# Waits of a hand-written scheduler: implied ones dropped, the last one put on the operation itself

## The chip, the cores and the metric

The kernel runs on all 8 cores of one Trainium2 chip, one launch, each core on its own share of the batch with no exchange between cores. The time is that of the slowest core, in microseconds of device time; a kernel's time is the median of its runs.

## What is computed

One layer of a hybrid decoder, on 8 prompts of 2048 tokens and 128 samples of 8 tokens, width 1024. Cut to what matters:

```python
def decoder_layer(x, c, s0, lb, ...):
    mod = (jax.nn.silu(c) @ w_ada + b_ada)[:, None, :]
    sh1, sc1, g1, sh2, sc2, g2 = jnp.split(mod, 6, axis=-1)
    h = rmsnorm(x, norm_pre_mix) * (1.0 + sc1) + sh1
    z = h @ w_in
    zq, zf, zi, zg, zu, zv = jnp.split(z, ...)
    oa, s_new = hgrn2_mixer(zq, zf, zi, zg, lb, gnorm_w, s0)      # gated linear recurrence, chunks of 64
    ob, v_rows = chunk_mlp_mixer(zu, zv, ln_v_g, ln_v_b, w_spatial, b_spatial)  # gating, chunks of 128
    m = jnp.concatenate([oa, ob], axis=-1) @ w_out
    x = x + g1 * rmsnorm(m, norm_post_mix)
    h2 = rmsnorm(x, norm_pre_ffn) * (1.0 + sc2) + sh2
    f = (jax.nn.silu(h2 @ w_gate) * (h2 @ w_up)) @ w_down         # 1024 -> 2816 -> 1024
    x = x + g2 * rmsnorm(f, norm_post_ffn)
    return x, s_new, v_rows
```

The outputs are the new x of prompts and samples, the recurrent states behind them, and the normalised v rows of the last chunk.

## The kernel before

Each core takes one prompt (2048 tokens, 16 tiles of 128) and 16 samples (128 tokens, one tile). The 17 tiles are worked off in three passes of 6, 6 and 5 tiles. Ahead of them stands the setup: w_ada in 12 loads, its product with the conditioning (L366), and the broadcasts of gates and norms (L390).

A pass goes through these stages, in this order of the code: loads of the tiles and of weights; `pre_norm` (squares on ACT L459, scale on DVE L472, transposes on PE L483, scale and shift on DVE L501 and POOL L505); the product for v (L588); the gate heads, four heads times two groups of columns (`fm_matmul` L543, ACT L603 to L612, DVE L620, L622, L629, L630, POOL L615 to L633); the sigmoid gate (DVE L648); u (L804); the mixing, a loop over tiles in which `front`, `frontB`, `chainA`, `chainB`, `epi` and `epiB` of neighbouring tiles are interleaved by hand (L659 to L790); the norm of v, `ln_front`, `ln_back`, `ln_tail` (L814 to L859); the product with w_out (L923) and `post_norm_res` (ACT L900, DVE L903, L905, POOL L907, DVE L912, POOL and DVE L915); `pre_norm` again; the FFN's first part over 22 columns of 128 (`fm_matmul` for gate and up, ACT L954, DVE L956, L962) with its weights through the ring `wring` of four buffers, loaded from POOL's queue (L527); the down product (L972) and `post_norm_res` again, and the store of the tile from SP's queue.

The order on each engine is the order of the calls. What ties engines together is `Sched`. It keeps a list of closures per engine. Every buffer is a `Buf` with its last writer `lw` and its readers `rd` as tickets (semaphore, value). Each of pe, act, dve and pool has one semaphore that its operations raise by one (a matmul group only with its last matmul); DMAs go round 32 semaphores, 16 for SP and 16 for POOL.

`op` and `dma` call `_deps`, which calls `_need` for each ticket that the operation reads or overwrites. `_need` skips a ticket of PE on PE, and one whose value this engine has waited for already (`waited`); else it appends a wait at once, as an instruction of its own ahead of the operation:

```python
        w = self.waited[eng]
        if w.get(key, 0) >= val:
            return
        w[key] = val
        sem = self._sem(key)
        self.lists[eng].append(lambda e, sem=sem, val=val: e.wait_ge(sem, val))
```

So an operation that reads two tiles and overwrites a third can have three or more waits ahead of it, in the order of its `reads` and `writes`, and two waits on one semaphore where the second value is the higher. What the engine named in a ticket had itself waited for isn't considered. ACT, DVE and POOL wait for their own earlier operations as well. `dma` adds a wait for the earlier DMA on the same semaphore. `emit` appends the waits for the outputs' stores to SP.

Of the kernel before, what the change touches and what calls it, by code (L numbers as in the profile page):

```python
# [22 lines left out]
class Buf:  # L23
    __slots__ = ("name", "lw", "rd")

    def __init__(self, name):
        self.name = name
        self.lw = None
        self.rd = []


class Sched:
    ENGS = ("pe", "act", "dve", "pool", "sp")

    def __init__(self, nc, es, n_dma_sems=32):
        self.nc = nc
        self.lists = {e: [] for e in self.ENGS}
        self.sems = {}
        for e in ("pe", "act", "dve", "pool"):
            self.sems[e] = es.enter_context(nc.semaphore("s_" + e))  # L40
        self.cnt = {e: 0 for e in ("pe", "act", "dve", "pool")}
        self.dsems = [es.enter_context(nc.semaphore("s_dma%d" % i)) for i in range(n_dma_sems)]
        self.dcnt = [0] * n_dma_sems
        self.dnext = 0
        self.dnext_pool = 0
        self.waited = {e: {} for e in self.ENGS}
        self.final_waits = []

    def _sem(self, key):
        return self.sems[key] if isinstance(key, str) else self.dsems[key]  # L50

    def _need(self, eng, tk):
        if tk is None:
            return
        key, val = tk
        if key == eng:
            if eng == "pe":
                return
            if val > self.cnt[eng]:
                return  # L60
        w = self.waited[eng]
        if w.get(key, 0) >= val:
            return
        w[key] = val
        sem = self._sem(key)
        self.lists[eng].append(lambda e, sem=sem, val=val: e.wait_ge(sem, val))

    def _deps(self, eng, reads, writes):
        for b in reads:
            self._need(eng, b.lw)  # L70
        for b in writes:
            self._need(eng, b.lw)
            for t in b.rd:
                self._need(eng, t)

    def op(self, eng, fn, reads=(), writes=(), signal=True):
        self._deps(eng, reads, writes)
        if signal:
            self.cnt[eng] += 1
            tk = (eng, self.cnt[eng])  # L80
            sem = self.sems[eng]
            self.lists[eng].append(lambda e, fn=fn, sem=sem: fn(e).then_inc(sem, 1))
        else:
            tk = (eng, self.cnt[eng] + 1)
            self.lists[eng].append(lambda e, fn=fn: fn(e))
        for b in reads:
            b.rd.append(tk)
        for b in writes:
            b.lw = tk
            b.rd = []  # L90
        return tk

    def dma(self, eng, fn, reads=(), writes=(), final=False):
        self._deps(eng, reads, writes)
        half = len(self.dsems) // 2
        if eng == "pool":
            k = half + self.dnext_pool
            self.dnext_pool = (self.dnext_pool + 1) % (len(self.dsems) - half)
        else:
            k = self.dnext  # L100
            self.dnext = (self.dnext + 1) % half
        if self.dcnt[k] > 0:
            self._need(eng, (k, self.dcnt[k]))
        self.dcnt[k] += 16
        tk = (k, self.dcnt[k])
        sem = self.dsems[k]
        self.lists[eng].append(lambda e, fn=fn, sem=sem: fn(e).then_inc(sem, 16))
        for b in reads:
            b.rd.append(tk)
        for b in writes:  # L110
            b.lw = tk
            b.rd = []
        if final:
            self.final_waits.append(tk)
        return tk

    def emit(self):
        for tk in self.final_waits:
            self._need("sp", tk)
        nc = self.nc  # L120
        lists = self.lists
        with nc.Block() as block:
            @block.tensor
            def _(e):
                for f in lists["pe"]:
                    f(e)

            @block.scalar
            def _(e):
                for f in lists["act"]:  # L130
                    f(e)

            @block.vector
            def _(e):
                for f in lists["dve"]:
                    f(e)

            @block.gpsimd
            def _(e):
                for f in lists["pool"]:  # L140
                    f(e)

            @block.sync
            def _(e):
                for f in lists["sp"]:
                    f(e)
# [881 lines left out]
```

## Time and profile before

| what | us |
|---|---|
| median of 3 runs | 1550.66 |
| lowest and highest run | 1542.77, 1552.25 |
| profiled execution, slowest core (span) | 1564.6 |
| the other cores in it | 1545.8 to 1562.9 |
| PE busy | 1021.4 (65%) |
| DVE busy | 636.4 (41%) |
| POOL busy | 498.3 (32%) |
| ACT busy | 278.8 (18%) |

The profile is of one execution, on its slowest core. PE is the matrix engine (PEld its weight loads), DVE the vector engine, ACT the scalar engine, POOL the GpSimd engine, SP the engine that only issues DMAs; an engine's name with a q is its sequencer. Semaphore instructions aren't counted as busy, but they are in the trace with their times; all of them have the line of `_need`, L66. An instruction's start is written when it starts to work; a wait's row appears when the wait is over. The chain is the work that ended last, followed back from the end: at each step to what released it.

### The profile page before, as it was taken

The page shows a single profiled execution, that of the slowest core. Times are in us where ns is not written, and L with a number is a line of the kernel's source. Part 1 is how long each engine was busy: PE and PEld are TensorE (multiplying, and loading weights), DVE is VectorE, ACT ScalarE, POOL GpSimd, SP SyncE. Part 2 cuts the span into 40 slices and gives each one's busy share as a digit, 9 for nine tenths or more (in the row PEclk, how much of TensorE's full clock was granted, in tenths as well). Part 3 has the DMA queues.
Part 4 walks back from the last instruction along what each step waited for, and adds up shares of the span by engine and source line. Part 5 has one row for each costly group of instructions (what it writes and reads, how often), then busy time and mean ns, then how long its engine had stood idle before and what let it go on. Part 6 is the DMA issues. An engine that isn't in the chain of part 4 may idle for free.

```text
span 1564.6 us, 19031 instructions; the slowest of 8 cores (1545.8 to 1564.6 us)
## 1 busy us (share of the span) xinstructions
PE 1021.4 (65%) x5760; PEld 568.7 (36%) x5760; DVE 636.4 (41%) x1042; ACT 278.8 (18%) x577; POOL 498.3 (32%) x589
## 2 busy tenths in 40 slices
PE   1136767646888794666756698877456544587787
PEld 0125424413544441333522454433223421343343
DVE  0013565555433221393735533312283654532322
ACT  0003222103111111222112111111222221211111
POOL 1112443234433312343323533312343202532311
PEclk9998877578999997788577799998788556798999
DMA  9997163000699925547000299952947240099951
GB/s 174 150 158 95 14 61 35 1 1 0 54 116 129 128 60 135 94 41 68 1 0 1 24 114 127 128 82 74 182 41 68 64 131 14 0 97 108 124 77 54
DMA packets 241940, 118.28 MB, mean 76 GB/s; under 512 B 189729, under 2 KB 225697, under 8 KB 241842
## 3 DMA queue, kind: packets, MB, share of 16 engines
q0 software_dynamic: 218544, 89.67, 51.3%
q1 hardware_dynamic: 23298, 27.40, 5.4%
q8 instruction: 49, 0.80, 0.2%
q14 instruction: 49, 0.40, 0.1%
HBM read 192.81 MB, written 13.89 MB: 132 GB/s over the span
## 4 chain that ended last, share of the span: by engine, by line
PE 43%; DMA 21%; DVE 13%; issue 11%; POOL 7%; ACT 3%; DVEq 1%; POOLq 0%; ACTq 0%; SPq 0%
PE ps L543 18%; PE ps L972 10%; DMA wring<-w_gate 6%; DMA arena<-w_ada 6%; DMA wring<-w_up 3%; PE ps L814 2%; POOL aT L505 2%; PE ps L785 2%; PE ps L588 2%; PE ps L770 2%; PE ps L390 2%; DVE arena L622 2%; POOL xres L915 2%; DMA warena<-w_down 1%; DVE warena L842 1%
## 5 line engine op out<-in xcount | busy, mean ns | idle before, releaser
L543 PE MATMUL ps<-aT,wring 128*128 128x512 bf16 (+2 forms) x2880 | 495.7, 331 | 133.8 <-DMA wring<-w_gate 35.7
L543 PEld LDWEIGHTS ps<-aT,wring 128*128 128x128 bf16 x2880 | 265.9, 101 | 363.9 <-issue 207.6
L972 PE MATMUL ps<-warena,arena 128*128 128x512 bf16 x748 | 165.3, 384 | 16.5 <-DMA warena<-w_down 16.0
L956 DVE SCALAR_TENSOR_TENSOR ftmp<-ftmp,ps 128x512 f32<-128x512 f32 (+2 forms) x132 | 70.3, 533 | 223.0 <-ACT ftmp L954 221.7
L527 POOL DMA_DIRECT2D wring<-w_gate x66 | 58.6, 888 | 253.4 <-PE ps L543 253.4
L483 PE MATMUL ps<-ident,xsr 128*128 128x128 f32 x272 | 55.0, 376 | 126.3 <-DVE xsr L472 126.3
L954 ACT ACTIVATE ftmp<-ps 128x512 f32<-128x512 f32 (+2 forms) x132 | 62.4, 472 | 396.8 <-PE ps L543 373.8
L972 PEld LDWEIGHTS ps<-warena,arena 128*128 128x128 bf16 x748 | 73.7, 99 | 107.1 <-issue 21.6
L483 PEld LDWEIGHTS ps<-ident,xsr 128*128 128x128 f32 x272 | 46.8, 199 | 135.6 <-issue 135.6
L962 DVE SCALAR_TENSOR_TENSOR arena<-ftmp,ps 128x512 bf16<-128x512 f32 (+2 forms) x132 | 70.3, 533 | 46.9 <-PE ps L543 34.9
L900 ACT ACTIVATE junk<-ps 128x512 bf16<-128x512 f32 x68 | 40.6, 597 | 243.8 <-PE ps L972 161.2
L505 POOL TENSOR_TENSOR aT<-ftmp,modT 128x512 bf16<-128x512 f32 x68 | 76.1, 1133 | 24.8 <-PE ps L483 10.3
L907 POOL TENSOR_TENSOR rstd<-rstd,nhalf 128x1 f32<-128x1 f32 x34 | 18.6, 548 | 183.7 <-DVE rstd L905 183.7
L774 POOL TENSOR_TENSOR st<-st,nhalf 128x4 f32<-128x4 f32 x17 | 21.4, 1258 | 139.3 <-DVE st L772 139.3
L366 PE MATMUL ps<-scT,arena 128*128 128x17 bf16 x384 | 12.1, 175 | 78.2 <-DMA arena<-w_ada 78.2
L527 POOL DMA_DIRECT2D wring<-w_up x66 | 58.4, 885 | 12.4 <-PE ps L659 6.2
L903 DVE TENSOR_TENSOR rstd<-ssq 128x1 f32<-128x1 f32 x34 | 5.3, 157 | 138.9 <-ACT junk L900 138.9
L629 DVE RECIPROCAL arena<-arena 128x512 f32<-128x512 f32 (+2 forms) x24 | 58.1, 2420 | 3.9 <-DVE arena L622 3.6
L527 POOL DMA_DIRECT2D wring<-w_in x48 | 43.5, 909 | 44.0 <-PE ps L543 43.6
L915 POOL TENSOR_TENSOR xres<-ftmp,xres 128x512 f32<-128x512 f32 x34 | 43.1, 1267 | 36.1 <-DVE ftmp L912 36.1
L848 PE MATMUL ps<-wsT,warena 128*128 128x128 bf16 x68 | 9.7, 295 | 59.8 <-DVE warena L842 51.6
L570 POOL DMA_DIRECT2D warena<-w_down x66 | 37.6, 575 | 31.0 <-DMA warena<-w_down 21.2
(161 smaller groups left out, 1305.0 us busy)
## 6 DMA issues: line engine op xcount, KB each, us to landing
warena<-w_down POOLq DMA_DIRECT2D x66, 256.0 KB, 8.6
wring<-w_gate POOLq DMA_DIRECT2D x66, 256.0 KB, 6.3
wring<-w_up POOLq DMA_DIRECT2D x66, 256.0 KB, 7.6
arena<-w_ada POOLq DMA_DIRECT2D x12, 1024.0 KB, 11.9
wring<-w_in POOLq DMA_DIRECT2D x48, 256.0 KB, 4.9
xres<-xp SPq DMA_DIRECT2D x16, 512.0 KB, 14.8
yp<-xres SPq DMA_DIRECT2D x16, 512.0 KB, 2.6
warena<-w_out POOLq DMA_DIRECT2D x3, 2048.0 KB, 33.4
```

The source lines that it names most:

```text
L483: S.op("pe", lambda e, r=r, c=c, cc=cc, bank=bank: e.transpose(out=ps[bank][:, cc * 128:(cc + 1) * 128], in_=xsr[:, r, c * 128:(c + 1) * 1 ...
L505: S.op("pool", lambda e, half=half, k=k, li=li, s_ap=s_ap, pat=pat, kw=kw, opat=opat, okw=okw: e.tensor_tensor(out=aT[:, half * 4:half * 4 ...
L527: S.dma("pool", lambda e, r=r, src_v=src_v, col0=col0: e.dma_start(out=wring[:, r], in_=src_v[:, :, col0:col0 + 128]), writes=[b_wring[r]])
L543: S.op("pe", lambda e, kc=kc: e.matmul(ps[bank][:, 0:n], lhsT=wring[:, r, kc, :], rhs=aT[:, kc, c0:c0 + n], start=(kc == 0), stop=(kc == 7 ...
L570: S.dma("pool", lambda e, j=j: e.dma_start(out=wd_sb(j), in_=w_down[j * 128:(j + 1) * 128, :]), writes=[b_wd[j]] + list(guards))
L629: S.op("dve", lambda e, ti=ti, n=n: e.reciprocal(out=Pinv[ti][:, 0:n], in_=Pb[ti][:, 0:n]), reads=[b_Pb[ti]], writes=[b_Pi[ti]])
L900: S.op("act", lambda e, half=half, col=col: e.activation(out=junk[:, half * 512:(half + 1) * 512], in_=ps[banks[half]][:, :], func=AF.Squa ...
L915: S.op("pool" if half == 0 else "dve", lambda e, half=half, k=k, li=li: e.tensor_tensor(out=xres[:, li, half * 512:(half + 1) * 512], in0= ...
L954: S.op("act", lambda e, bg=bg, k=k, n=n: e.activation(out=ftmp[:, k, 0:n], in_=ps[bg][:, 0:n], func=AF.Tanh, scale=0.5), reads=[b_ps[bg]], ...
L956: S.op("dve", lambda e, bg=bg, k=k, n=n: e.scalar_tensor_tensor(out=ftmp2[:, k, 0:n], in0=ftmp[:, k, 0:n], scalar=1.0, in1=ps[bg][:, 0:n], ...
L962: S.op("dve", lambda e, bu=bu, k=k, n=n, j=j, c0=c0: e.scalar_tensor_tensor(out=actT(j, c0, n), in0=ftmp2[:, k, 0:n], scalar=0.5, in1=ps[b ...
L972: S.op("pe", lambda e, j=j, li=li, half=half, bank=banks[half]: e.matmul(ps[bank][:, :], lhsT=actT(j, li * 128, 128), rhs=wd_sb(j)[:, half ...
```

## The change

`_need` no longer appends a wait; it collects (semaphore, highest value) in a dictionary. The new `_waits` goes through that dictionary in the order DMA semaphores first, then act, dve, pe, pool, and keeps what the engine doesn't know yet. For each one kept, `_known` notes its value and also everything that the ticket's own engine had waited for when it issued that operation (`seen`). All but the last of the kept waits are appended as instructions as before; the last is put on the operation or the DMA itself (`_wait_ge`). For a group of matmuls that is the group's first. The operations, their order, buffers, semaphores and DMAs stay as they are.

```diff
--- before.py
+++ after.py
@@ -45,11 +45,22 @@
         self.dnext_pool = 0
         self.waited = {e: {} for e in self.ENGS}
         self.final_waits = []
+        self.seen = {}
 
     def _sem(self, key):
         return self.sems[key] if isinstance(key, str) else self.dsems[key]
 
-    def _need(self, eng, tk):
+    def _known(self, eng, tk):
+        key, val = tk
+        w = self.waited[eng]
+        if w.get(key, 0) >= val:
+            return
+        w[key] = val
+        for (k, v) in self.seen.get(tk, ()):
+            if w.get(k, 0) < v:
+                w[k] = v
+
+    def _need(self, eng, tk, out):
         if tk is None:
             return
         key, val = tk
@@ -58,31 +69,49 @@
                 return
             if val > self.cnt[eng]:
                 return
-        w = self.waited[eng]
-        if w.get(key, 0) >= val:
+        if self.waited[eng].get(key, 0) >= val:
             return
-        w[key] = val
-        sem = self._sem(key)
-        self.lists[eng].append(lambda e, sem=sem, val=val: e.wait_ge(sem, val))
+        if out.get(key, 0) < val:
+            out[key] = val
 
     def _deps(self, eng, reads, writes):
+        out = {}
         for b in reads:
-            self._need(eng, b.lw)
+            self._need(eng, b.lw, out)
         for b in writes:
-            self._need(eng, b.lw)
+            self._need(eng, b.lw, out)
             for t in b.rd:
-                self._need(eng, t)
+                self._need(eng, t, out)
+        return out
+
+    def _waits(self, eng, out):
+        kept = []
+        for key in sorted(out, key=lambda k: (isinstance(k, str), str(k))):
+            if self.waited[eng].get(key, 0) < out[key]:
+                kept.append((key, out[key]))
+                self._known(eng, (key, out[key]))
+        for (key, val) in kept[:-1]:
+            sem = self._sem(key)
+            self.lists[eng].append(lambda e, sem=sem, val=val: e.wait_ge(sem, val))
+        return [(self._sem(k), v) for (k, v) in kept[-1:]]
 
     def op(self, eng, fn, reads=(), writes=(), signal=True):
-        self._deps(eng, reads, writes)
+        last = self._waits(eng, self._deps(eng, reads, writes))
         if signal:
             self.cnt[eng] += 1
             tk = (eng, self.cnt[eng])
-            sem = self.sems[eng]
-            self.lists[eng].append(lambda e, fn=fn, sem=sem: fn(e).then_inc(sem, 1))
+            self.seen[tk] = tuple(self.waited[eng].items())
         else:
             tk = (eng, self.cnt[eng] + 1)
-            self.lists[eng].append(lambda e, fn=fn: fn(e))
+
+        def run(e, fn=fn, last=last, sem=self.sems[eng], signal=signal):
+            i = fn(e)
+            for (s_, v) in last:
+                i._wait_ge(s_, v)
+            if signal:
+                i.then_inc(sem, 1)
+
+        self.lists[eng].append(run)
         for b in reads:
             b.rd.append(tk)
         for b in writes:
@@ -91,7 +120,7 @@
         return tk
 
     def dma(self, eng, fn, reads=(), writes=(), final=False):
-        self._deps(eng, reads, writes)
+        out = self._deps(eng, reads, writes)
         half = len(self.dsems) // 2
         if eng == "pool":
             k = half + self.dnext_pool
@@ -100,11 +129,19 @@
             k = self.dnext
             self.dnext = (self.dnext + 1) % half
         if self.dcnt[k] > 0:
-            self._need(eng, (k, self.dcnt[k]))
+            self._need(eng, (k, self.dcnt[k]), out)
+        last = self._waits(eng, out)
         self.dcnt[k] += 16
         tk = (k, self.dcnt[k])
-        sem = self.dsems[k]
-        self.lists[eng].append(lambda e, fn=fn, sem=sem: fn(e).then_inc(sem, 16))
+        self.seen[tk] = tuple(self.waited[eng].items())
+
+        def run(e, fn=fn, last=last, sem=self.dsems[k]):
+            i = fn(e)
+            for (s_, v) in last:
+                i._wait_ge(s_, v)
+            i.then_inc(sem, 16)
+
+        self.lists[eng].append(run)
         for b in reads:
             b.rd.append(tk)
         for b in writes:
@@ -115,8 +152,11 @@
         return tk
 
     def emit(self):
-        for tk in self.final_waits:
-            self._need("sp", tk)
+        for (key, val) in self.final_waits:
+            if self.waited["sp"].get(key, 0) < val:
+                self.waited["sp"][key] = val
+                sem = self._sem(key)
+                self.lists["sp"].append(lambda e, sem=sem, val=val: e.wait_ge(sem, val))
         nc = self.nc
         lists = self.lists
         with nc.Block() as block:
```

## Rows read from the trace of the kernel before

**Rows 1.** The page's chain that ended last: shares of the span by engine and line.

```profile
PE 43%; DMA 21%; DVE 13%; issue 11%; POOL 7%; ACT 3%; DVEq 1%; POOLq 0%; ACTq 0%; SPq 0%
PE ps L543 18%; PE ps L972 10%; DMA wring<-w_gate 6%; DMA arena<-w_ada 6%; DMA wring<-w_up 3%; PE ps L814 2%; POOL aT L505 2%; PE ps L785 2%; PE ps L588 2%; PE ps L770 2%; PE ps L390 2%; DVE arena L622 2%; POOL xres L915 2%; DMA warena<-w_down 1%; DVE warena L842 1%
```

**Rows 2.** Windows: stretch, us, busy us (instructions) by engine, PEclk, DMA share, GB/s.

```profile
172.00:222.00 50.00, 29.89 (x148) 14.79 (x147) 40.95 (x34) 14.42 (x27) 21.86 (x33) 0.85 0.41 40
...
398.00:548.00 150.00, 124.56 (x728) 69.75 (x726) 50.35 (x91) 21.56 (x44) 53.12 (x67) 0.98 1.08 112
```

**Rows 3.** Instructions of line L66, the waits: engine, count, duration ns min/median/max, first and last.

```profile
L66 DVEq EVENT_SEMAPHORE  x1687: 21/21/21, 5.6 to 1560.5; - x188
L66 PEldq EVENT_SEMAPHORE  x1200: 51/51/51, 4.7 to 1547.4; - x172
L66 POOLq EVENT_SEMAPHORE  x1098: 17/17/17, 1.3 to 1559.1; - x183
L66 ACTq EVENT_SEMAPHORE  x1064: 17/17/17, 7.4 to 1556.2; - x178
```

**Rows 4.** Chain in order of time, norm loop: start us, us, what.

```profile
320.95 1.90 PE ps L814 x8
...
322.87 0.02 ACTq L66
...
322.98 0.02 ACTq L66
...
323.04 0.60 ACT arena L820
```

**Rows 5.** Chain in order of time, gate heads, scan to reciprocal on DVE.

```profile
184.99 0.91 DVE arena L622
...
185.93 0.02 DVEq L66
...
186.00 0.02 DVEq L66
...
186.06 0.09 DVE arena L629
```

**Rows 6.** Chain in order of time, one period of the mix tiles.

```profile
261.92 2.02 PE ps L785 x2
...
264.07 0.04 ACT arena L787
...
264.56 0.60 ACT arena L768
...
265.30 1.84 PE ps L770 x8
...
268.44 0.55 PE ps L692 x4
...
269.08 0.69 DVE Sbf L696
269.77 0.61 DVE Sst L698
...
271.10 2.02 PE ps L785 x2
```

**Rows 7.** Chain in order of time, post-norm behind w_out.

```profile
356.38 0.17 DVE rstd L905
...
356.68 0.55 POOL rstd L907
...
357.32 0.76 DVE ftmp L912
...
358.28 1.28 POOL xres L915
```

**Rows 8.** Chain in order of time, backs of the norm of v.

```profile
340.08 1.47 DVE warena L842
...
341.68 0.60 PE ps L848 x4
```

## Prediction

> **What bounds the kernel now.** I read the page's chain first: which work ended last, followed back [rows 1]. PE holds 43% of it and DMA 21%; 11% is "issue", where an engine waits for nothing that the profile shows, and the sequencers' own rows (DVEq, POOLq) come on top. So waits, as such, are on the chain and not only beside it.
>
> Second, the busy time by stage [rows 2]. The FFN's first part (398 to 548 us, one pass of three) has a DMA share of 1.08 and PE busy for 124.56 us of 150: the w_gate, w_up and w_down loads bound it, and an engine that starts 0.1 us sooner waits for the same load. The page's chain shows the same of the w_ada loads (6% of the span) and shows L972, the down product, as 10% of PE work without a gap worth naming [rows 1]. What is left is loops in which an engine hands a tile to the next one, some microseconds apart. There the change can act.
>
> Third, the waits themselves [rows 3]. Each is an instruction of its own: 1687 on DVE, 1200 on PE, 1098 on POOL, 1064 on ACT. On PE one takes 51 ns, on DVE 21, on POOL and ACT 17. But the duration isn't the price.
>
> Fourth, the chain's rows in order of time give the price. In the norm loop PE ends at 322.85 (320.95 + 1.90); ACT's three waits are passed at 322.87 to 322.98, and ACT starts at 323.04 [rows 4]: 0.19 us behind its releaser, (322.98 - 322.87) / 2 = 0.055 a wait. ACT had been idle; the three are worked off one behind the other only once the first, the one on PE, is released. On DVE the same costs (186.00 - 185.93) = 0.07 a wait, and two waits put the reciprocal 0.16 behind the scan's end at 185.90 [rows 5]. Where an instruction has a wait less, the gap goes with it: L696 starts 0.09 behind PE's end at 268.99, and L698 behind it, which has none to pass, at once (269.08 + 0.69 = 269.77) [rows 6]. PE with a single wait starts 0.14 behind ACT (264.56 + 0.60 = 265.16, then 265.30) [rows 6]. POOL starts 0.13 behind DVE in one place (356.55 to 356.68) and 0.20 in another (358.08 to 358.28), so 0.06 to 0.07 for a further wait [rows 7].
>
> **The change, part by part.** No operation, DMA, buffer or order of operations changes. Three things do.
>
> *The last wait rides on the operation.* Every operation with waits loses one instruction. What a carried wait costs isn't in this trace, for none is carried. It is bounded from both sides: at worst a whole wait, so nothing is saved; at best nothing, so ACT saves 0.055, DVE 0.07, POOL 0.06, PE its whole 0.14. I take half for ACT, DVE and POOL (27, 35, 30 ns) and 51 ns on PE, the wait instruction's own duration [rows 3]: the release has still to be seen and the operation to be started, but an instruction has no longer to be run and the next one fetched in between. By the Trainium skill (Perfetto Trace Analysis, the per-instruction lifecycle) an instruction of DVE or ACT is decoded before it waits, in a queue behind the sequencer, while an instruction of the sequencer's own waits inside it; no row of before shows the first case. By it the saving would lie at the upper end.
>
> *The waits are sorted, DMA first, then act, dve, pe, pool.* For an ACT operation that PE releases, the act and dve waits are now passed while ACT idles and the pe wait, the late one, rides. That is worth a whole step for each that used to stand behind the late one. Where DVE waits for itself and for POOL (L622, L629), the own wait stays ahead and the pool one rides: one step of the two is saved.
>
> *Implied waits go.* ACT's L787 needs PE (L785) and POOL (L776); PE had waited for that POOL operation, so the pool wait falls away, since pe sorts ahead of pool. In the other order (act ahead of dve) an implied one is kept. This adds nothing to the steps that I count already.
>
> Now the loops, counted from the code and priced per handoff:
>
> - Gate heads (L597 to L635), 8 groups a pass, 24 in all. The own DVE chain L620, L622, L629 has two handoffs of two waits [rows 5]: 2 x 69 ns x 24 = 3.3 us, and 3.3 at either bound.
> - Mix tiles, 17. A period has L785 to ACT L787 (two waits, 263.94 to 264.07), ACT to PE L770 (265.16 to 265.30), PE to DVE L696, DVE to PE L692 [rows 6]: 55 + 27 + 51 + 35 + 51 = 219 ns, 3.7 us. Bounds: 17 x 55 = 0.9; 17 x (110 + 140 + 70 + 140) = 7.8.
> - Norm of v, fronts: ACT to PE, some 13 times: 13 x (27 + 51) = 1.0; bounds 0 and 2.5. Backs, 17: L842 to PE L848 (341.55 to 341.68 [rows 8]), PE to DVE L857 (two waits, as in [rows 5]), and L831 to L842: 51 + 104 + 35 = 190 ns, 3.2 us; bounds 1.2 and 5.9.
> - Post-norm behind w_out, 17 tiles: L903 to L905, to POOL L907, to L912, to POOL L915, to DVE L915 [rows 7]: 3 x 35 + 30 + 91 = 226 ns, 3.8 us; bounds 1.0 and 6.6. Behind w_down the same runs under PE's next tile and costs nothing either way.
> - Pre-norm, 6 times. Head: four handoffs (to DVE, POOL, DVE, PE), 35 + 30 + 35 + 51 = 151 ns. Then three rounds of two POOL waits, one of DVE and one of PE: 3 x 146 = 438. Six ACT squares in a row, each waiting for the one before: 6 x 27 = 162. 0.75 us each, 4.5 in all; bounds 0 and 10.
>
> Sum 3.3 + 3.7 + 1.0 + 3.2 + 3.8 + 4.5 = 19.5 us; bounds 6.4 and 36. Left out are the setup, the sigmoid gate and the sample loop, which have the same handoffs in smaller number.
>
> In the FFN I count nothing: behind a PE release POOL issues a load, and the load's place in the busy DMA engines hides the 30 ns of POOL and 51 of PE. Without that cover it would be 66 x 81 ns = 5.3 us more of a gain. What is late next in the gate heads is DVE's own work (40.95 us of 50 busy [rows 2]); in the tile loops it is PE's own matmuls.
>
> **The sum against the runs.** The profiled execution's span is 1564.6 us on the slowest core, 13.9 above the median of 1550.66. 1564.6 - 19.5 = 1545.1; I carry the difference over to the median: 1550.7 - 19.5 = 1531.
>
> **The rivals.**
>
> *The carried wait costs what the separate one did.* Then only the lower bounds are left, 6.4 us: 1544. For it: release and start have to be seen by the same engine. Against it: 51 of PE's 140 ns are the instruction itself [rows 3].
>
> *DVE's waits were free already.* A gap between two DVE operations might be the pipeline's and not the wait's. Then the DVE terms go: 3.3, 17 x 35 = 0.6, 17 x 139 = 2.4, 17 x 105 = 1.8 and 6 x 175 = 1.1 us, 9.2 together, and 10.3 are left: 1540. Against it stands L698, which starts without a gap, beside L629 with 0.16 [rows 5, 6]. This is the case by the Trainium skill (VectorE: DVE Perf Modes, "The DRAIN you can't avoid"), which finds a chain of eight copies no longer with a semaphore behind each; the trace here does not agree, with 0.16 us against none.
>
> *Slower: the carried wait is released later than the separate one.* The place is each handoff of the loops above: 24 x 2 + 17 x 4 + 13 x 2 + 17 x 3 + 17 x 5 + 6 x 22 = 410 of them. The lower bound of 6.4 us is used up at 6.4 / 410 = 16 ns a handoff; over 1% slower it is from (15.5 + 6.4) / 410 = 53 ns. With 80 ns, about the smallest handoff with one wait (DVE's 0.09), it would be 32.8 - 6.4 = 26 us slower: 1577. For it speaks only that the trace has no carried wait.
>
> *More than summed.* The carried wait is free and the loops left out gain too: 40 us or more, 1511.
>
> **How the numbers follow.** A measurement of this kernel can tell about 1%, 15.5 us, from no change. Forecast 0.60: 1531, between 1515 (36 us) and 1540. Carried wait no cheaper 0.18: 1544. DVE free 0.08: 1540. Slower 0.07: 1577. More than summed 0.07: 1511. The range 1512 to 1546 leaves out the slower case and most of the last. Faster by over 1% (under 1535): five sixths of the forecast, 0.50, and the last case, 0.07: 0.57. Slower 0.07. The rest, 0.36, within 1%.
>
> **What would show it.** Waits as instructions: PE's 1200 down to under 500, ACT's and DVE's to half or less. In the chain, DVE behind PE under 0.07 where it was 0.09, PE behind DVE under 0.10 where it was 0.14, ACT L787 under 0.08 where it was 0.13; the FFN's stage unchanged at some 150 us; a mix tile 0.2 us shorter than its 9.2 (261.92 to 271.10 [rows 6]). It is wrong if the single-wait handoffs stay as they are (then 1544) or if the tile loops shorten while the span doesn't (then another chain, of loads, stood right behind).

## The result and the profile after

The changed kernel took 1500.83 us (median of 4 runs, 1495.85 to 1501.76), the kernel before beside it 1548.28 (median of 4): 0.9679 of it, 95% interval 0.9645 to 0.9713. That is 47 us faster, where 19.5 were forecast; 1500.83 lies below the range of 1512 to 1546. Compared again later, on two chips, it gave 0.9673 (e13) and 0.9684 (e17). Some executions of every kernel run some per cent slower, whatever the kernel; the times and ratios here and below leave them out.

The page of the changed kernel: its span, the busy time of the engines and the chain that ended last. The code's lines lie 40 higher than before (L785 is now L825).

```profile
span 1498.8 us, 15487 instructions; the slowest of 8 cores (1477.8 to 1498.8 us)
...
PE 1010.5 (67%) x5760; PEld 560.7 (37%) x5760; DVE 643.2 (43%) x1042; ACT 278.9 (19%) x577; POOL 501.8 (33%) x589
...
PE 46%; DMA 24%; DVE 16%; POOL 6%; ACT 4%; issue 3%; SPq 0%; DVEq 0%; POOLq 0%; ACTq 0%
```

The work is the same: PE's 5760 matmuls, DVE's 1042 operations, and about the same busy time. What is gone is the time between them: "issue" fell from 11% of the chain [rows 1] to 3%, and with it 19031 - 15487 = 3544 instructions. The waits that are left as instructions, all on line L95 now, in the form of [rows 3]:

```profile
L95 ACTq EVENT_SEMAPHORE  x505: 17/17/17, 107.0 to 1487.3; - x169
L95 DVEq EVENT_SEMAPHORE  x473: 21/21/21, 5.3 to 1494.5; - x158
L95 PEldq EVENT_SEMAPHORE  x400: 51/51/51, 5.3 to 1477.8; - x134
L95 POOLq EVENT_SEMAPHORE  x229: 17/17/17, 15.1 to 1428.6; - x115
```

One period of the mix tiles in the chain (start us, us, what), to be laid beside [rows 6]:

```profile
252.46 2.02 PE ps L825 x2
...
254.50 0.60 ACT arena L827
255.10 0.50 ACT arena L808
...
255.64 1.86 PE ps L810 x8
...
258.80 0.55 PE ps L732 x4
...
259.38 0.69 DVE Sbf L736
260.06 0.61 DVE Sst L738
...
260.72 0.61 PE ps L732 x4
261.32 2.02 PE ps L825 x2
```

Each gap between two engines is the next row's start less the end of the row before it. ACT L827 starts 0.02 behind PE's end; it was 0.13 with two waits. PE L810 starts 0.04 behind ACT L808's end at 255.60; it was 0.14 with one. DVE L736 starts 0.03 behind PE; it was 0.09 with one. The period is 261.32 - 252.46 = 8.86 us; it was 9.18.

The norm of v, front and back, in the same view, beside [rows 4] and [rows 8]:

```profile
307.49 1.92 PE ps L854 x8
...
309.43 0.61 ACT arena L860
...
311.85 0.76 DVE warena L882
...
312.66 0.61 PE ps L888 x4
```

Three waits ahead of ACT took 0.19 us; the carried one takes 0.02, and PE behind DVE 0.05 for 0.13. Two further stretches in the same view: scan to reciprocal in the gate heads, beside [rows 5], and the post-norm behind w_out, beside [rows 7].

```profile
179.33 0.70 DVE arena L662
...
180.06 0.02 DVEq L95
...
180.12 1.75 DVE arena L669
...
1282.69 0.17 DVE rstd L945
...
1282.93 0.55 POOL rstd L947
...
1283.51 0.76 DVE ftmp L952
...
1284.34 1.28 POOL xres L955
```

Here one separate wait is left on DVE (its own ticket sorts ahead of POOL's) and costs what it did before: 0.09 us behind the scan's end where two made 0.16. POOL starts 0.07 behind DVE; it was 0.13 and 0.20.

### The profile page after: what moved, and what is told of

The parts are those of the page before. It is cut to its first block, busy times and chain, and to the rows that moved or that the text cites. A ratio compares the mean times of both kernels' runs of the same rounds, so it can differ in the third digit from the quotient of the medians.

```text
span 1498.8 us, 15487 instructions; the slowest of 8 cores (1477.8 to 1498.8 us)
## 1 busy us (share of the span) xinstructions
PE 1010.5 (67%) x5760; PEld 560.7 (37%) x5760; DVE 643.2 (43%) x1042; ACT 278.9 (19%) x577; POOL 501.8 (33%) x589
## 4 chain that ended last, share of the span: by engine, by line
PE 46%; DMA 24%; DVE 16%; POOL 6%; ACT 4%; issue 3%; SPq 0%; DVEq 0%; POOLq 0%; ACTq 0%
PE ps L583 19%; PE ps L1012 11%; DMA wring<-w_gate 8%; DMA arena<-w_ada 6%; DVE arena L669 4%; PE ps L963 3%; DMA warena<-w_down 3%; DMA wring<-w_up 3%; PE ps L854 2%; POOL aT L545 2%; PE ps L825 2%; PE ps L628 2%; PE ps L810 2%; DVE arena L662 2%; DMA o_ss<-xsr 1%
## 5 line engine op out<-in xcount | busy, mean ns | idle before, releaser
L583 PE MATMUL ps<-aT,wring 128*128 128x512 bf16 (+2 forms) x2880 | 485.7, 329 | 109.1 <-DMA wring<-w_gate 31.4
```

The source lines that it names most:

```text
L583: S.op("pe", lambda e, kc=kc: e.matmul(ps[bank][:, 0:n], lhsT=wring[:, r, kc, :], rhs=aT[:, kc, c0:c0 + n], start=(kc == 0), stop=(kc == 7 ...
```

## Where the 47 us come from, by stretch

To set the forecast's loops against the traces I took, for each core and pass, the time from a loop's first matmul (or DVE operation) to the next loop's, the median over the 8 cores, and summed the three passes. The kernel before's profiled execution was 14 us slower than its median, so that its stretches that wait for loads are to be read with less confidence. A second pair is better there: e3 and e4, two of the experiments below, ran on one chip, and their profiled executions lie within 2 us of their medians. In all rows but the FFN's e3 has the waits of before and e4 those of the changed kernel; in the FFN's row it is the other way round.

| stretch, three passes | before | after | gain | gain, e3 to e4 | forecast |
|---|---|---|---|---|---|
| gate heads | 140.5 | 136.5 | 4.0 | 3.8 | 3.3 |
| sigmoid gate and u | 75.6 | 68.5 | 7.1 | 6.6 | 0 (left out) |
| mix tiles, sample tile too | 212.2 | 202.6 | 9.6 | 7.9 | 3.7 |
| norm of v | 116.8 | 111.0 | 5.8 | 5.8 | 4.2 |
| w_out, post-norm; then pre-norm's transposes | 102.6 + 38.4 | 95.5 + 37.0 | 8.5 | 6.6 | 6.0 |
| setup up to v's product | 162.2 | 156.8 | 5.4 | 3.2 | 0.8 (one pre-norm) |
| down product, up to the next v's product or the end | 276.6 | 269.6 | 7.0 | 7.2 | 1.5 (two pre-norms) |
| v's product | 30.3 | 30.7 | -0.4 | 1.0 | 0 |
| FFN, first part | 400.3 | 382.0 | see e3, e18 | -5.7 | 0 |

Here v's product is the one of L588. The forecast's 4.5 us for six pre-norms is split by where they run: three behind w_out, one in the setup, two behind the down product. The rows above the FFN's sum to 47.0 us, and from e3 to e4 to 42.1; with the 6 to 8 us of the FFN (below) the second sum, 48 to 50, comes close to the 47 that were measured.

## The experiments

Each kernel differs from the changed one (or from the one before) in the scheduler, two of them also in the order of the gate heads. A letter for a theory in the quoted expectations holds only within the group that ran together (e1 to e4, e5 to e8, e9 to e12, e13 to e16, e17 and e18). "Base" is the kernel before on the same chip, run beside the others of its group.

| run | what | us | base | ratio, 95% interval |
|---|---|---|---|---|
| e1 | carried, nothing dropped or sorted | 1507.61 | 1548.41 | 0.9729 (0.9683 to 0.9775) |
| e2 | dropped and sorted, nothing carried | 1534.26 | 1548.41 | 0.990 (0.987 to 0.993) |
| e3 | the change in the FFN's first part alone | 1544.52 | 1548.41 | 0.9982 (0.9953 to 1.001) |
| e4 | the change everywhere else | 1507.63 | 1548.41 | 0.9734 (0.9689 to 0.978) |
| e5 | e2, PE's carried | 1531.28 | 1548.55 | 0.9896 (0.9848 to 0.9943) |
| e6 | e2, DVE's carried | 1517.01 | 1548.55 | 0.9797 (0.9752 to 0.9843) |
| e7 | e2, ACT's carried | 1530.18 | 1548.55 | 0.9872 (0.9835 to 0.9909) |
| e8 | e2, POOL's carried | 1528.24 | 1548.55 | 0.9858 (0.9818 to 0.9898) |
| e9 | the change, PE's not carried | 1526.48 | 1559.17 | 0.9783 (0.9743 to 0.9822) |
| e10 | the change, one POOL wait of the heads not carried | 1517.01 | 1559.17 | 0.973 (0.9692 to 0.9769) |
| e11 | the change, that POOL operation a group later | 1510.14 | 1559.17 | 0.9672 (0.964 to 0.9705) |
| e12 | full reduction, latest carried | 1507.10 | 1559.17 | 0.9663 (0.9631 to 0.9695) |
| e13 | the change again | 1501.93 | 1553.53 | 0.9673 (0.9633 to 0.9713) |
| e14 | as e9 | 1508.77 | 1553.53 | 0.9709 (0.968 to 0.9737) |
| e15 | as e11 | 1495.94 | 1553.53 | 0.9642 (0.9601 to 0.9682) |
| e16 | e12 and e11 together | 1495.92 | 1553.53 | 0.9612 (0.9583 to 0.9641) |
| e17 | the change again | 1515.82 | 1566.10 | 0.9684 (0.9635 to 0.9733) |
| e18 | as e4 | 1520.29 | 1566.10 | 0.9707 (0.9643 to 0.9771) |

The base moves by 18 us (1548.4 to 1566.1) from group to group, so kernels of different groups are set side by side by their ratios. A ratio is known to 0.003 to 0.006, so a difference of two ratios to some 7 to 12 us.

### Carrying against dropping (e1, e2)

e1 takes out what `_known` learns from the other engine's ticket and the sorting; e2 leaves all waits as instructions:

```diff
 e1, in _known:
-        for (k, v) in self.seen.get(tk, ()):
-            if w.get(k, 0) < v:
-                w[k] = v
 e1, in _waits:
-        for key in sorted(out, key=lambda k: (isinstance(k, str), str(k))):
+        for key in out:
 e2, in _waits (n is all of them):
-        for (key, val) in kept[:-1]:
+        n = len(kept) - (1 if False else 0)
+        for (key, val) in kept[:n]:
...
-        return [(self._sem(k), v) for (k, v) in kept[-1:]]
+        return [(self._sem(k), v) for (k, v) in kept[n:]]
```

> Nothing implied is dropped, the order of the waits is that of the code; the last wait of each operation is carried. Theory P (price of a handoff: a carried wait costs nothing, since ACT and DVE start 23 ns behind a release where a separate wait made it 83 and 93): each handoff on the chain loses one wait, the single ones, which are most, their only one; 35 of the change's 47 us come, 1513. Rival D (the gain is in the dropped and reordered waits, fewer things for the sequencers to work off): under 15 us, 1535 or more.

> Implied waits are dropped and the rest sorted as in the change, but all stay instructions of their own. Theory P: only handoffs with two or three waits lose something, some 150 on the chain, 60 to 70 ns each, 8 to 10 us: 1539. Rival D: most of the 47 us, 1515 or less.

By ratio e1 gains 2.7% (42 us), e2 1.0% (15 to 16 us), both together 3.2%. Carrying is the larger part; the two overlap, since a wait that was dropped can't be made cheaper. It is the larger part by number: of the 5184 waits that the kernel before has as instructions, SP's included, e1 is rid of 2991 and e2 of 945, and a wait that went is worth 14 ns of the time in e1 and 16 in e2. e2's chain shows what a dropped wait leaves behind:

```profile
256.00 2.02 PE ps L826 x2
...
258.10 0.60 ACT arena L828
258.70 0.50 ACT arena L809
...
259.33 1.84 PE ps L811 x8
...
265.13 2.02 PE ps L826 x2
```

ACT starts 0.08 behind PE (258.02 to 258.10) with one wait, where two made 0.13 and the carried one 0.02. PE still needs 0.14. The period is 9.13 us, between 9.18 and 8.86: in this loop dropping gives 0.05 and carrying 0.27.

### Engine by engine (e5 to e8, e9, e14)

Each is e2 with the last wait carried on one engine; e9 and e14 are the changed kernel with the carrying taken from PE:

```diff
-        for (key, val) in kept[:-1]:
+        n = len(kept) - (1 if eng == "dve" else 0)    # e5 "pe", e7 "act", e8 "pool"; e9, e14: eng != "pe"
+        for (key, val) in kept[:n]:
...
-        return [(self._sem(k), v) for (k, v) in kept[-1:]]
+        return [(self._sem(k), v) for (k, v) in kept[n:]]
```

> Implied waits dropped and sorted as in the change (1534 us by itself); the last wait is carried on PE alone. Theory P: about 140 handoffs to PE on the chain, 0.106 us each by PE's rows (0.136 behind a release before, some 0.03 without a wait), 12 to 15 us: 1520. Rival O (one engine's waits hold all the gain, PE's, whose wait instruction is the dearest): the full 33 us, 1502.

> As before, carried on DVE alone. Theory P: some 220 handoffs to DVE on the chain, 0.06 us each, 12 to 14 us: 1521. Rival O: 0 to 2 us, 1533.

> As before, carried on ACT alone. Theory P: some 75 handoffs, 0.06 us, 4 to 5 us: 1530. Rival O: 1534.

> As before, carried on POOL alone (its loads too). Theory P: some 75 to 118 handoffs, 0.064 us, 5 to 7 us, and the FFN's loads 0.2 us earlier, most of it hidden: 1527. Rival O: 1534.

> The changed kernel, but PE keeps its last wait as an instruction of its own; ACT, DVE, POOL and SP carry theirs. Theory A (a carried wait is free on each engine, and the gains of the engines add up as priced one by one): what PE's carrying alone brought on top of the dropping, 3 us, is what is lost: 1504. Theory B (handoffs behind one another on one chain gain together; alone, PE's gain was hidden behind the other engines' waits): PE's handoffs on the chain (about 130, 0.07 to 0.09 us each) come back: 9 to 12 us, 1510 to 1513.

> The changed kernel with PE's last waits as instructions of their own, against the changed kernel on one chip. Theory A (PE's carrying is worth what it brought on top of the dropping): 3 us over the changed kernel. Theory B (its gain was hidden as long as the other engines' waits stood in the same chains): 10 to 15 us over it, spread over the FFN, the mix tiles, the norm of v and the sigmoid gate with u.

Against e2's 0.990 by ratio: PE 0.0004 (0.6 us; 3 by the medians of the two groups), DVE 0.0103 (16 us), ACT 0.0028 (4 us), POOL 0.0042 (6.5 us). With some 7 to 9 us of uncertainty on each, only DVE's is clear of zero. DVE's and POOL's are as large as expected, ACT's nearly; PE's is far below the 12 to 15 expected. Yet PE's handoff did become short. e5, in the chain:

```profile
255.54 2.02 PE ps L826 x2
...
258.24 0.50 ACT arena L809
...
258.78 1.87 PE ps L811 x8
...
264.55 2.02 PE ps L826 x2
```

PE starts 0.04 behind ACT for 0.14, and its next piece takes 1.87 for 1.84: of the 0.09 saved 0.03 come back in the first matmuls, so the row of the handoff alone overstates it. The period is 9.01, 0.12 shorter than e2's: 17 periods, 2 us. The rest of PE's share doesn't show as long as other waits stand beside it. With the others carried, PE's is worth more, though how much is open: e14 takes 6.8 us longer than e13 on the same chip by the medians, 5.6 by the ratios (0.0036), and e9 takes 0.0099 or 15 us more than e17, the changed kernel on e9's chip in a later group. The traces agree better than the times: by the stretches above, summed without the FFN, the changed kernel is 10 us shorter in both pairs (e14 to e13, e9 to e17), most of it in the norm of v (4.7 and 2.0), the sigmoid gate with u (2.0 and 2.2) and behind the down product (1.7 and 3.2). That speaks for theory B. The four shares on top of e2 sum to 27 us; all four together give 34 (0.990 to 0.968), and a PE share of 10 instead of 0.6 would fill the gap, but the intervals are too wide to show it.

### The FFN (e3, e4, e18)

A switch in the scheduler turns the change on or off at the FFN's first loop:

```diff
+            S.on = True      # e3; e4 and e18 the reverse: _known, the sorting and the carrying only where S.on
             first_act = [True]
             for j in range(NJ):
...
+            S.on = False
             if pas < 2:
```

> The change is made inside the FFN's first loop alone (22 columns a pass, three passes); elsewhere waits are as before. Theory L (the loop is paced by the round trip of a ring buffer, release by PE, issue on POOL, landing, use; after the change POOL's load starts 0.39 us behind PE's release where it was 0.59): 66 times 0.2 to 0.25 us, 13 to 16 us less, 1533. Rival B (my prediction's step: the DMA engines are the bound there and hide it): 0 to 2 us less, 1547.

> The change everywhere but in the FFN's first loop. Theory L: 47 less 15, 32 us less, 1516. Rival B: all of the 47, 1501 to 1503.

> The changed kernel as the base on this chip, beside the one that leaves the FFN's first part unchanged: 0.968 of the kernel before.

> The change everywhere but in the FFN's first loop, against the changed kernel on one chip. If the loads hide the waits there (the prediction's step): 0 to 3 us over the changed kernel. If the FFN gains once the rest is fast: 5.3 us over it, the price without cover, or up to 8, as the difference of two ratios from two chips had it.

The time alone can't settle it: e3 gains 2.8 us by its ratio, but no gain at all lies within its interval; e18 against e17 is 3.6 us longer by the ratios (0.0023) and 4.5 by the medians, with intervals of 8 to 10 us on either side. The stage itself is clearer, each pair on one chip, summed over three passes, median of the cores: 389.5 us in e4 and 383.7 in e3; 400.0 in e18 and 391.7 in e17. So the loop is 6 to 8 us shorter with the change. It also differs where its code doesn't: by 1 us among the other kernels on e18's chip that carry all its waits (391.7 to 392.5 in e10, e11, e12 and e17), by 5 on e13's (382.2 to 387.5 in e13, e15 and e16). One pass of it on the slowest core, before and after (window, us, busy us of PE, PEld, DVE, ACT, POOL, PEclk, DMA share, GB/s):

```profile
398.00:536.00 138.00, 119.75 (x707) 67.77 (x705) 49.50 (x89) 21.56 (x44) 50.07 (x64) 0.99 1.07 110
```

```profile
381.00:511.00 130.00, 119.70 (x705) 68.27 (x703) 49.73 (x89) 21.60 (x44) 50.27 (x64) 0.98 1.10 116
```

The DMA engines are as busy as they were, so the loads still bound it; 116 GB/s for 110 are the same loads in less time. I read it so: POOL issues a load sooner once PE has released the buffer, and so the DMA engines are fed better. For it speaks e8, where POOL's waits alone are carried, its loads' too: the loop takes 382.2 us there, and 387.0 to 389.2 in e5, e6 and e7 on the same chip. No run changed the loads alone, so the cause is argued and not shown.

### The gate heads: a copy that stands behind POOL's multiply (e10, e11, e15)

In e6 the heads took 131.9 us, in the changed kernel 136.5, with the same work on DVE. The timeline (start us, us, engine line op out<-in) of one group's end, first the changed kernel, then e6:

```profile
652.19 0.72 POOL L673 TENSOR_TENSOR arena<-arena 128x256 bf16<-128x256 f32 x1 [0.41 <-DVE arena L669]
652.24 0.71 DVE L660 COPY vout<-arena 128x8 f32<-128x8 f32 x1
```

```profile
662.57 0.16 DVE L661 COPY vout<-arena 128x8 f32<-128x8 f32 x1
662.59 0.73 POOL L674 TENSOR_TENSOR arena<-arena 128x256 bf16<-128x256 f32 x1 [0.47 <-DVE arena L670]
```

The same copy of 8 elements a partition takes 0.16 us when it starts 0.02 ahead of POOL's multiply, and 0.71, to just behind the multiply's end, when it starts 0.05 after it. POOL's wait, once carried, lets the multiply win more often. The copy of 128x8 in the kernel before, in e2 (nothing carried) and in e8 (POOL's carried); in e8 the heads take 140.5 us, in e5 and e7 on its chip 137:

```profile
L620 DVE COPY vout<-arena 128x8 f32<-128x8 f32 x12 | 6.3, 524 | 41.0 <-ACT arena L612 28.6 <-ACT arena L603 11.6 <-POOL vout L625 0.8
```

```profile
L661 DVE COPY vout<-arena 128x8 f32<-128x8 f32 x12 | 3.9, 328 | 41.6 <-ACT arena L653 27.5 <-ACT arena L644 12.8 <-POOL vout L666 1.2
```

```profile
L661 DVE COPY vout<-arena 128x8 f32<-128x8 f32 x12 | 7.6, 633 | 45.8 <-ACT arena L653 30.2 <-ACT arena L644 14.7 <-POOL vout L666 0.9
```

So most of the holding up is older than the change: in the kernel before this copy took 524 ns on average, and the one of 128x4 behind the longer multiply 1227, as after. e10 takes the carrying from this one multiply; e11 and e15 issue it a group later, behind the copy:

```diff
 e10: the multiply's op(..., carry=False), its last wait an instruction
 e11, e15:
+                    while kd_late:
+                        kd_late.pop(0)([b_vout])      # the multiply of the group before, reads vout too
                     S.op("pool", ... kb = 1 - f ...)
...
-                    S.op("pool", ... kdT = kb * Pinv ...)
+                    kd_late.append(lambda extra, ...: S.op("pool", ... kdT = kb * Pinv ..., reads=[...] + extra))
```

> The changed kernel, but in the gate heads the last wait of POOL's multiply of kb and 1/P stays an instruction of its own, nothing else. Theory C (with a carried wait POOL's multiply starts ahead of DVE's small copy of the next group, which then is held until the multiply ends; with the wait separate the copy is ahead): the copy of 128x8 falls from 654 ns on average to about 230, the gate heads from 136 to 132 us a core, the kernel 4 us shorter: 1497. Rival D (the copy's length has no bearing on the end): same time as the changed kernel, 1501, or longer by the 12 waits on POOL's side, 1502.

> The changed kernel, but in the gate heads POOL's multiply of kb and 1/P is issued a group later and behind DVE's small copy of that group (it waits for the copy), and kb's own operation follows it. Theory C (the multiply holds the copy up): the copies take 0.16 to 0.2 us in all groups instead of 0.65 and 1.23, 12 x 0.49 + 12 x 1.05 = 18 us of DVE time in the heads; as the heads are bound by DVE's chain, 8 to 18 us of it come off: 1483 to 1493. Rival D (it holds up whatever DVE does next): the scan or the reciprocal grows by what the copy loses, and the time stays within 4 us of 1501.

> The changed kernel once more, beside the three others of this call on the same chip, as their base: 0.968 of the kernel before by the first comparison. No theories differ on it.

> The changed kernel with POOL's multiply of kb and 1/P in the gate heads issued a group later, behind DVE's small copy, against the changed kernel on one chip. Theory C (the copy held up by the multiply lengthens the heads, and the heads are on the chain): the heads 8 us shorter, as the trace of the first run of it has them beside the changed kernel's on another chip, and the time 8 us below the changed kernel. Rival D (what the heads gain is waited off behind them, for POOL or for a load): within 3 us of it.

The heads came out as theory C has them: 132.8 us in e10, 128.4 in e11 and 128.5 in e15, against 136.6 in e13. The copies (busy us, mean ns | idle before), the changed kernel and then e15:

```profile
L660 DVE COPY vout<-arena 128x4 f32<-128x4 f32 x8 | 9.8, 1227 | 0.0
L660 DVE COPY vout<-arena 128x8 f32<-128x8 f32 x12 | 7.8, 654 | 42.9 <-ACT arena L652 41.7 <-ACT arena L643 0.8 <-POOL vout L665 0.5
```

```profile
L672 DVE RECIPROCAL arena<-arena 128x256 f32<-128x256 f32 x8 | 14.0, 1753 | 7.8 <-POOL arena L676 7.7
...
L676 POOL TENSOR_TENSOR arena<-arena 128x256 bf16<-128x256 f32 x8 | 11.6, 1453 | 13.0 <-DVE vout L658 10.4 <-DVE arena L672 2.6
...
L658 DVE COPY vout<-arena 128x8 f32<-128x8 f32 x12 | 3.4, 282 | 38.5 <-ACT arena L653 38.5
...
L658 DVE COPY vout<-arena 128x4 f32<-128x4 f32 x8 | 1.3, 158 | 0.0
```

The copy of 128x4 falls from 1227 to 158 ns. But the reciprocal overwrites what the late multiply reads and now waits for POOL, 7.7 us in this form alone, so that a good part of what the copies save is given back inside the loop. The time followed in e15: 4.8 us below e13 by the ratios (0.0031), 6.0 by the medians, most of the 8; the intervals overlap. It did not follow on the other chip: e11, the same kernel, is at 0.9672 against the changed kernel's 0.967 to 0.968, and e10's time is not shorter at all (0.973), though the heads of both are. What took the gain there, rival D's waiting further on or something else, isn't settled.

### What the waits left over cost (e12, e16)

The reduction is carried on: of an operation's waits the one whose ticket was issued last is taken first and is the one that is carried; 904 waits stay as instructions, for 1640.

```diff
-        for key in sorted(out, key=lambda k: (isinstance(k, str), str(k))):
+        late = lambda k: (eng in ("pe", "act", "dve") and not isinstance(k, str), self.born[(k, out[k])])
+        for key in sorted(out, key=late, reverse=True):
...
+        kept.reverse()
```

> The changed kernel with a full reduction: of an operation's waits the one whose ticket was issued last comes first in the reduction and is the one that is carried (for PE, ACT and DVE a DMA's ticket counts as the last), so that 904 waits are left as instructions where the changed kernel has 1640. Theory A (each stand-alone wait on the chain costs 55 to 105 ns, and about 70 of those left are on it): 1495 to 1497. Rival (the waits left are passed before the late one and cost nothing): 1501.

> The full reduction with the later carried wait (904 waits left) and the multiply of kb and 1/P issued a group later, both together, against the changed kernel on one chip. If both gains are real and lie in different places: 8 + 5 = 13 us below it. If the heads' gain is waited off: 5 us below. If neither: the same.

e12 alone is 0.9663, about 2 us below the changed kernel's ratios and not to be told from them; 5 were expected. The waits left over were not all free, though: e12's heads take 129.1 us, where e17's on the same chip take 136.8. DVE's own wait ahead of the scan and the reciprocal is the carried one now, and these start 0.02 to 0.03 behind their releaser instead of 0.09, and the copy of 128x8 averages 443 ns for 654. As in e10 and e11, what the heads gained on this chip doesn't show in the time. e16, with the later multiply, took 1488.31 to 1496.97 us, all of its runs below all of e13's (1497.81 and up): 6.0 us by the medians, 9.5 by the ratios, where 13 were expected for both. It has the lowest ratio here, but its median is e15's (1495.9 both), so the full reduction adds little to the later multiply.

## Why the prediction was wrong

**The price of a carried wait: mis-sized.** The step "I take half for ACT, DVE and POOL ... and 51 ns on PE" is refuted by the rows after. With the wait carried, ACT starts 0.02 behind its releaser, DVE 0.03, POOL 0.07, PE 0.05. With one separate wait it was 0.08 (e2), 0.09, 0.13 and 0.14. The saving is 0.06, 0.06, 0.06 and 0.09: at the "at best" end for ACT and POOL, near it for DVE, and over my 0.051 for PE. So the release seen and the operation started, which I had set at half of a wait, are within the 0.02 to 0.07 that is left; a whole step of 0.06 to 0.09 went with the wait as an instruction. The rule of the Trainium skill that the prediction weighed (Perfetto Trace Analysis, the per-instruction lifecycle: an instruction waits decoded, in a queue behind the sequencer) agrees: by it the saving would lie at the upper end, and there it lies for ACT and POOL; PE's 0.09 is short of its whole 0.14. For PE a part is given back in the next piece (1.84 to 1.87).

**The loops left out: the step that cost most.** "Left out are the setup, the sigmoid gate and the sample loop, which have the same handoffs in smaller number." For the sigmoid gate that is false: it has 24 groups with three handoffs each, as many as the heads, and no long DVE work to bound it. The chain of before shows it, had I read that stretch:

```profile
221.76 3.59 PE ps L543 x8
...
225.54 0.61 ACT arena L646
...
226.38 0.70 DVE arena L648
...
227.21 2.77 PE ps L543 x16
```

From the end of one row to the start of the next it is 0.19 ahead of ACT, 0.23 ahead of DVE, 0.13 ahead of PE: 0.55 us a group. The same after the change:

```profile
214.50 6.99 PE ps L583 x24
...
221.51 0.61 ACT arena L686
...
222.21 0.70 DVE arena L688
...
222.96 1.92 PE ps L583 x8
```

0.02, 0.09 and 0.05: 0.16. Where a group stands on the chain it gains 0.39; 7.1 us came of this stretch and u, 6.6 from e3 to e4.

For the setup "in smaller number" is false too: its broadcasts are 44 small blocks, each handed from DVE to PE. Of its 5.4 us (3.2 from e3 to e4) 2.4 lie ahead of its first transposes (L352, which start at 10.6 us for 13.0, at 10.5 in e13). The broadcasts gained far more than reached the end: DVE's L461 of the first pre-norm is done at 134 us for 147 (medians of the cores), but POOL's L463 behind it, which had started at once, now stands behind POOL's issuing of loads until 142. With the FFN the loops left out hold 15 to 20 of the 28 us that were missing.

**The FFN at nothing: wrong in size, right in kind.** Its loads do bound it, but "without that cover it would be 5.3 us" was the better figure; the stage shows 6 to 8. The window of [rows 2] that I read as this stage, 398 to 548 us, also took in 11 us of the down product, which starts at 536.6: one pass of the loop takes 138 us on that core and 132.5 in the median of the cores, not 150.

**Mix tiles: 9.6 for 3.7 (7.9 from e3 to e4).** The period shortened by 0.32, not 0.219: 17 x 0.32 = 5.4. The rest lies in what the loop does outside the period, the first tile and the sample tile in the third pass (87.3 to 83.2 us there, 4.1 of the 9.6), which the term did not count.

**Behind the down product: 7 for 1.5.** "Behind w_down the same runs under PE's next tile and costs nothing either way" holds for all tiles of a pass but the last. Behind the last one its post-norm, the store, the loads of the next tiles and the head of the next pre-norm stand on the chain one after the other; from the last matmul to the end of the post-norm it is 5.1 us in e3 and 4.6 in e4, in either of the first two passes. How much of the rest is handoffs and how much the store and the loads isn't settled.

**Norm of v 5.8 for 4.2, gate heads 4.0 for 3.3, post- and pre-norm behind w_out 8.5 for 6.0 (6.6 from e3 to e4).** Nearly as forecast, with two caveats. In the post-norm the price was too low and the count too high: a tile's period fell from 4.14 us (POOL L915 at 358.28 and 362.42) to 3.74 in the third pass, 0.40 for 0.226, but in the first two passes the chain after the change stays with w_out's matmuls, not with the post-norm. And in the heads 1.5 us were given back at DVE's copy of 128x8 (6.3 to 7.8 us in all), which no step had in view; where the copy mostly comes ahead, in e6 and e10, the heads are 4 to 5 us shorter than in the changed kernel.

**The sum's bounds.** The upper bound, 36 us, was that of the loops counted, and the range ended near it. From e3 to e4 42 us lie in the loops counted and left out together, without the FFN. The rival "more than summed" (1511, chance 0.07) had the right mechanism: carried for next to nothing, left-out loops gain too. It deserved more: the two unknowns it is made of, a price with no row and loops that I hadn't read, both pointed the same way.

**The other rivals.** That a carried wait costs as much as a separate one falls with e1 (0.973), that it is released later falls with every row above. That DVE's waits were free falls with e6: DVE's carrying alone is worth 16 us, the most of any engine. The Trainium skill (VectorE: DVE Perf Modes, "The DRAIN you can't avoid") finds no cost for a semaphore; carried waits come near it (0.02 to 0.03 between dependent DVE operations, against none where there is no wait), separate ones don't (0.07 for each further one).

**What was named as evidence.** PE's waits under 500 (400), ACT's and DVE's to half or less (505 of 1064, 473 of 1687), DVE behind PE under 0.07 (0.03), PE behind DVE under 0.10 (0.05), ACT L787 under 0.08 (0.02) all came; the tile shortened by 0.32 for 0.2. Only "the FFN's stage unchanged" didn't.

## What to carry to other kernels

A wait that is an instruction of its own costs a step each time the engine is idle when the release comes, here 0.06 to 0.09 us; carried by the operation, what is left from release to start is 0.02 to 0.07. So put the wait that ends last on the operation and the early ones ahead of it. When a saving is per handoff, count every loop whose chain hands work from engine to engine before pricing any: here more than half of the missing gain lay in loops that had been left out by eye. A gain in one chain ends where the next chain begins, as at POOL's loads in the setup. And a handoff that gets faster can change who starts first: look for pairs of operations that hold each other up.

## What the runs showed of the hardware that I had not expected

DVE's copy and POOL's multiply, on different tiles with no wait between them, hold each other up: 0.16 us for the copy ahead of the multiply, 0.71 behind it, and 1.23 on average behind the longer multiply (1.51 us) for a copy of 4 elements a partition. It works the other way too: issued behind the copy, and so beside the scan, POOL's multiply of 128x256 took 1.45 us on average in e15 where it took 0.72. The Trainium skill (SBUF — State Buffer, "Who interferes with whom") has this: a DVE copy in a two-port mode, or a DVE operation with two inputs from SBUF, and a GpSimd operation take a shared pair of ports in turn, and the order of issue decides who is held. The rows here agree, down to a start difference of 0.02 to 0.05 us, and the scan does have two inputs from SBUF; in which mode the copy ran no row shows.
